# Two sequence halves in turn at every layer, the residual held whole, the next norm made inside the output projection

## The edit

The program is reordered so that each layer runs on the first half of the sequence and then on the second. The residual tile holds all 2048 tokens, and x comes in eight pieces of 256 tokens. While one half is in its output projection, the other half's rows are scaled into `hT` (the list `bg`); the reciprocal root is made by Ln and Exp on ScalarE, at a fixed place of the next input projection (`hooks`). The four first norms of the first half are issued ahead of the first input projection; the second half's squares are summed inside it. The tables for the spatial mixing are loaded per layer, and there are three weight slots in place of four. In layer A the v part no longer runs in two token halves; in the output projection both blocks of 512 tokens follow each other for each weight tile. The last output projection ends with two blocks of 256 tokens, and the results are stored from `x_sb` in smaller pieces.

The core of the diff (the arithmetic of both mixers is unchanged):

```diff
+PC = 256
+NPC = SEQ // PC
+PPP = T // PC
...
-NSLOT = 4
+NSLOT = 3
...
-        x_sb = sb("x_sb", [128, KD, T], F32)
+        x_sb = sb("x_sb", [128, KD, SEQ], F32)
...
-        rstd = [sb(f"rstd{i}", [128, TB], F32) for i in range(2)]
+        rstd = sb("rstd", [128, T], F32)
...
+        def load_wtile(idx, slot=None, split=False, after=()):
+            if slot is None:
+                slot = state["slot"]
+                state["slot"] = (slot + 1) % NSLOT
+            s = slot
+            more = ()
+            if s == NSLOT:
+                more = tuple(("v", k, i) for k in range(NTC) for i in range(4))
+            if split:
+                for hf in range(2):
+                    P.add("pool", lambda e, s=s, idx=idx, hf=hf: e.dma_start(
+                        out=wbuf[s][:, hf * 2048:(hf + 1) * 2048], in_=wt_d[idx][:, hf * 2048:(hf + 1) * 2048]),
+                        reads=tuple(after), writes=(("w", s, hf),) + more, dsem=("w", s, hf))
+            else:
+                P.add("pool", lambda e, s=s, idx=idx: e.dma_start(out=wbuf[s], in_=wt_d[idx]),
+                      reads=tuple(after), writes=wk(s) + more, dsem=("w", s))
             return s
 
...
+        def input_x(q, after=()):
+            P.add("sp", lambda e, q=q: e.dma_start(out=x_sb[:, :, q * PC:(q + 1) * PC], in_=x_d[:, q, :, :]),
+                  reads=tuple(after), writes=tuple(("x", k, q) for k in range(KD)), dsem=("ld", q))
...
+        def load_wsb(la):
+            P.add("sp", lambda e, la=la: e.dma_start(out=wsb[:, :], in_=wsb_d[la]), writes=(("wsb",), ("wsTm",)), dsem=("wsb",))
...
+        def rstd_from(b, t0, n):
+            r = rstd[:, t0 % T:t0 % T + n]
+            P.add("act", lambda e: e.activation(out=r, in_=banks[b][:, 0:n], func=AF.Ln, scale=1.0 / D, bias=eps_t[:, 0:1]),
+                  reads=(("bank", b), ("eps",)), writes=rs_keys(t0, n))
+            P.add("act", lambda e: e.activation(out=r, in_=r, func=AF.Exp, scale=-0.5),
+                  reads=rs_keys(t0, n), writes=rs_keys(t0, n))
+
+        def make_rstd(t0, n):
             b = next_bank()
+            a = (t0 // TB) % 2
+            o = t0 % TB
+            P.add("pe", lambda e: e.matmul(banks[b][:, 0:n], lhsT=ones_f[:, :].bitcast(F32R), rhs=acc[a][:, o:o + n].bitcast(F32R), start=True, stop=True),
+                  reads=(("acc", a, o // PC), ("acc", a, (o + n - 1) // PC), ("ones",)), writes=(("bank", b),))
+            rstd_from(b, t0, n)
...
+        def first_norm(q):
+            b = next_bank()
+            t0 = q * PC
+            h0 = (q % 2) * 2048
+            sv = sqb0[:, h0:h0 + 2048].rearrange("p (k t) -> p k t", k=KD)
+            kk = tuple(("y", (q % 2) * 2 + i, j) for i in range(2) for j in range(PPP))
+            for k0 in (0, 4):
+                P.add("act", lambda e, k0=k0: e.activation(out=sv[:, k0:k0 + 4, :], in_=x_sb[:, k0:k0 + 4, t0:t0 + PC], func=AF.Square),
+                      reads=tuple(("x", k, q) for k in range(k0, k0 + 4)), writes=(("sqb", q % 2, k0),) + kk)
+                for k in range(k0, k0 + 4):
+                    P.add("pe", lambda e, k=k: e.matmul(banks[b][:, 0:PC], lhsT=ones_bf[:, :], rhs=sv[:, k, :], start=(k == 0), stop=(k == KD - 1)),
+                          reads=(("sqb", q % 2, k0), ("onesb",)) + kk, writes=(("bank", b),))
+            rstd_from(b, t0, PC)
             for k in range(KD):
+                scale_h(0, k, t0, PC)
+
+        def scale_h(l, k, t0, n):
+            g = C_GN + l * 8 + k
+            h0 = t0 % T
+            P.add("dve", lambda e: e.scalar_tensor_tensor(
+                out=hT[:, k, h0:h0 + n], in0=x_sb[:, k, t0:t0 + n], scalar=cst[:, g:g + 1], in1=rstd[:, h0:h0 + n], op0=ALU.mult, op1=ALU.mult),
...
+        def out_block(s, dd, dmc, p, t0, n):
+            W = wbuf[s].rearrange("p (d k c) -> p d k c", d=2, k=KI)
+            b = next_bank()
+            g0 = p * T + t0
+            for k in range(KI):
+                P.add("pe", lambda e, k=k: e.matmul(banks[b][:, 0:n], lhsT=W[:, dd, k, :], rhs=y_sb[:, k, t0:t0 + n], start=(k == 0), stop=(k == KI - 1)),
+                      reads=wk(s) + yk(k, t0, n), writes=(("bank", b),))
+            P.add("dve", lambda e: e.tensor_tensor(out=x_sb[:, dmc, g0:g0 + n], in0=banks[b][:, 0:n], in1=x_sb[:, dmc, g0:g0 + n], op=ALU.add),
+                  reads=(("bank", b),) + xk(dmc, g0, n), writes=xk(dmc, g0, n))
+            sum_sq(g0, n, dmc)
...
+        def out_proj(base, p, bg):
+            for dp in range(4):
+                s = load_wtile(base + dp)
+                for dd in range(2):
+                    for tb in range(NTB):
+                        out_block(s, dd, 2 * dp + dd, p, tb * TB, TB)
+                        for _ in range(2):
+                            if bg:
+                                bg.pop(0)()
...
+        def out_proj_last(base, p):
             slots = []
+            finish = []
+            for bi, (t0, n) in enumerate(((0, TB), (TB, PC), (TB + PC, PC))):
                 for dp in range(4):
+                    if bi == 0:
+                        slots.append(load_wtile(base + dp, slot=(NSLOT if dp == 3 else None)))
                     for dd in range(2):
+                        out_block(slots[dp], dd, 2 * dp + dd, p, t0, n)
+                        if finish:
+                            finish.pop(0)()
+                g0 = p * T + t0
+                finish = [(lambda g0=g0, n=n: make_rstd(g0, n))]
+                for k0 in (0, 2, 4, 6):
+                    def fin(k0=k0, g0=g0, n=n):
+                        for k in (k0, k0 + 1):
+                            scale_out(k, g0, n)
+                        for q in pcs(g0, n):
+                            output_y(q, k0, k0 + 2)
+                    finish.append(fin)
+            for f in finish:
+                f()
+
+        def in_proj_a(l, base, p, hooks):
+            la = l // 2
...
+        def in_proj_a(l, base, p, hooks):
+            la = l // 2
+            for nb in range(4):
+                s = load_wtile(base + nb, split=True)
+                W = wbuf[s].rearrange("p (k c) -> p k c", k=KD)
+                for tc in range(NTC):
...
+                    for h in hooks.pop((nb, tc), ()):
+                        h()
...
+            P.add("act", lambda e: e.activation(out=rstdv[:, :], in_=ssvs[:, :], func=AF.Ln, scale=1.0 / DI, bias=eps_t[:, 0:1]),
+                  reads=(("ssvs",), ("eps",)), writes=(("rstdv",),))
+            P.add("act", lambda e: e.activation(out=rstdv[:, :], in_=rstdv[:, :], func=AF.Exp, scale=-0.5),
+                  reads=(("rstdv",),), writes=(("rstdv",),))
...
+        def in_proj_b(l, base, p, hooks):
+            lb = l // 2
+            unit = 0
+            for j in range(KI):
+                s = load_wtile(base + j)
...
+                    unit += 1
+                    for (bk, m) in ((bC, 1), (bX, 2), (bZ, 3), (bB, 0)):
+                        for k in range(KD):
+                            P.add("pe", lambda e, bk=bk, W=W, m=m, k=k, t0=t0: e.matmul(
+                                banks[bk][:, :], lhsT=W[:, m, k, :], rhs=hT[:, k, t0:t0 + TB], start=(k == 0), stop=(k == KD - 1)),
+                                reads=wk(s) + hk(k, t0, TB), writes=(("bank", bk),))
+                    for h in hooks.pop(("b", j, tb), ()):
+                        h()
+                    P.add("act", lambda e, j=j, ts=ts: e.activation(out=xcb[ts][:, 0:2], in_=halo[:, lb, j, :], func=AF.Copy),
+                          reads=(("halo", lb, j),), writes=(("xch", ts), ("wx", ts)))
...
+        input_x(0)
+        P.add("sp", lambda e: e.dma_start(out=cst[:, :], in_=cst_d[:, :]), writes=(("cst",),), dsem=("cst",))
+        for q in range(1, PPP):
+            input_x(q)
+        for q in range(PPP):
+            first_norm(q)
+
+        def second_norm(hooks):
+            hooks[(0, 7)] = [lambda: load_wsb(0), lambda: [input_x(q) for q in range(PPP, NPC)]]
+            at = [(1, t) for t in range(NTC)] + [(2, t) for t in range(NTC)]
+            todo = [(tb, k) for tb in range(NTB) for k in range(KD)]
+            for place, (tb, k) in zip(at, todo):
+                hooks[place] = [lambda tb=tb, k=k: sum_sq(T + tb * TB, TB, k)]
+            hooks[(3, 3)] = [lambda: make_rstd(T, TB), lambda: make_rstd(T + TB, TB)]
+
+        for l in layers:
+            for p in range(NPASS):
+                o = 1 - p
+                hooks = {}
+                first = l == 0 and p == 0
+                prev_last = l == layers[-1] and p == 1
+                if first:
+                    second_norm(hooks)
                 else:
+                    place = (0, 2) if l % 2 == 0 else ("b", 0, 0)
+                    hooks[place] = [lambda o=o: [make_rstd(o * T + tb * TB, TB) for tb in range(NTB)]]
+                    if prev_last:
+                        n = 0
+                        for tb in range(NTB):
+                            for k in range(KD):
+                                g0 = o * T + tb * TB
```

(78 more changed lines are left out.)

290 lines of the change are left out of this document (102 added, 188 removed).

## What the kernel has to compute

```python
def rmsnorm(x, g):
    y = x * lax.rsqrt(jnp.mean(x * x, axis=-1, keepdims=True) + EPS)
    return y * g

def mixer_a(h, w_in, v_norm_g, w_s, b_s, w_out):
    u, v, z = jnp.split(h @ w_in, 3, axis=-1)            # each (b, s, D_INNER)
    v = rmsnorm(v, v_norm_g)
    vc = v.reshape(b, s // CHUNK, CHUNK, A_GROUPS, D_INNER // A_GROUPS)
    ws = jnp.where(causal[None], w_s, 0)                 # (G, T, S), lower triangle
    mixed = jnp.einsum("gts,bnsgc->bntgc", ws, vc) + bias_per_position_and_group
    return (u * mixed.reshape(b, s, D_INNER) * jax.nn.silu(z)) @ w_out

def mixer_b(h, w_in, w_conv, w_out):
    bg, cg, xs, z = jnp.split(h @ w_in, 4, axis=-1)      # each (b, s, D_INNER)
    conv = causal_conv3(cg * xs, w_conv)                 # depthwise, along the sequence
    return (bg * conv * jax.nn.silu(z)) @ w_out

def reference(x, ...):
    for i in range(4):
        h = rmsnorm(x, norm_g[i])
        x = x + (mixer_a if i % 2 == 0 else mixer_b)(h, ...)
    return rmsnorm(x, final_g)
```

## The kernel as it stood

| what | before |
|---|---|
| time, median of 3 runs (lowest to highest) | 2111.23 us (2111.17 to 2178.82) |
| profiled execution: span of the slowest core | 2109.5 us |
| spans of the 8 cores in it | 2100.7 to 2109.5 us |
| TensorE busy, matmuls | 2048.8 us (97%), 9769 |
| VectorE busy | 1099.0 us (52%) |
| ScalarE busy | 635.2 us (30%) |
| chain that ended last, TensorE's share | 94% |
| moved by DMA, mean rate | 171.84 MB, 81 GB/s |

### Its profile

One profiled execution on the slowest core, in us unless ns is written; L12 is line 12 of the kernel. 1 busy time (PEld: TensorE's weight loads), 2 busy tenths in 40 slices (PEclk: granted clock), 3 DMA queues, 4 the chain that ended last, 5 costly groups with the idle time before them and its releaser, 6 DMA issues.

```text
span 2109.5 us, 27409 instructions; the slowest of 8 cores (2100.7 to 2109.5 us)
## 1 busy us (share of the span) xinstructions
PE 2048.8 (97%) x9769; PEld 934.1 (44%) x9769; DVE 1099.0 (52%) x1498; ACT 635.2 (30%) x1362; POOL 76.7 (4%) x148
## 2 busy tenths in 40 slices
PE   5999999999999999999979999999999999999996
PEld 1444444444444444444424444444444444444442
DVE  2366565554436566555453655655542564755545
ACT  3611133322541123332254113332316211333221
POOL 0000000000000000000000000000000000000000
PEclk8999999999999999999989999999999999999998
DMA  7634345442454344443545434443433542454432
GB/s 153 130 64 77 54 73 97 78 80 41 80 100 80 61 80 80 80 80 71 110 141 100 73 68 80 78 75 71 78 64 68 94 75 41 80 101 79 80 61 80
DMA packets 29540, 171.84 MB, mean 81 GB/s; under 512 B 2528, under 2 KB 2656, under 8 KB 10848
## 3 DMA queue, kind: packets, MB, share of 16 engines
q0 software_dynamic: 20736, 151.00, 40.6%
q1 hardware_dynamic: 8672, 19.09, 2.7%
HBM read 312.69 MB, written 8.39 MB: 152 GB/s over the span
## 4 chain that ended last, share of the span: by engine, by line
PE 94%; DVE 3%; DMA 2%; ACT 1%; issue 1%; DVEq 0%; SPq 0%; ACTq 0%; POOLq 0%
PE bank L412 42%; PE bank L375 21%; PE bank L307 19%; PE bank L334 10%; PE bank L381 1%; DMA wslot<-wt 1%; DVE rstd L275 1%; DVE v_sb L288 1%; DMA x_sb<-x 1%; DVE v_sb L312 0%; ACT sq L252 0%; PE bank L266 0%; DVE hT L288 0%; DVE acc L255 0%; PE bank L270 0%
## 5 line engine op out<-in xcount | busy, mean ns | idle before, releaser
L412 PE MATMUL bank<-hT,wslot 128*128 128x512 bf16 x4096 | 885.4, 379 | 0.0
L412 PEld LDWEIGHTS bank<-hT,wslot 128*128 128x128 bf16 x4096 | 400.5, 98 | 483.3 <-issue 1.0
L375 PE MATMUL bank<-hT,wslot 128*128 128x512 bf16 x2048 | 462.9, 379 | 0.0
L307 PE MATMUL bank<-y_sb,wslot 128*128 128x512 bf16 x2048 | 444.7, 379 | 0.0
L307 PEld LDWEIGHTS bank<-y_sb,wslot 128*128 128x128 bf16 x2048 | 199.7, 98 | 240.8 <-issue 2.1
L375 PEld LDWEIGHTS bank<-hT,wslot 128*128 128x128 bf16 x2048 | 195.2, 98 | 212.3
L334 PE MATMUL bank<-wslot,hT 128*128 128x512 bf16 x1024 | 234.3, 389 | 19.4 <-DVE hT L288 13.1
L420 DVE TENSOR_TENSOR xc<-bank,tm 128x512 f32<-128x512 f32 x128 | 88.4, 691 | 207.5 <-PE bank L412 207.5
L385 ACT ACTIVATE tsz<-bank 128x512 f32<-128x512 f32 x128 | 76.5, 597 | 379.6 <-PE bank L375 379.6
L387 DVE TENSOR_TENSOR tsz<-bank,tsz 128x512 f32<-128x512 f32 x128 | 88.5, 692 | 162.5 <-PE bank L375 155.3
L334 PEld LDWEIGHTS bank<-wslot,hT 128*128 128x128 bf16 x1024 | 101.1, 99 | 150.8 <-issue 37.7
(11 more groups left out here) (41 smaller groups left out, 940.5 us busy)
## 6 DMA issues: line engine op xcount, KB each, us to landing
wslot<-wt POOLq DMA_DIRECT2D x144, 1024.0 KB, 8.8
x_sb<-x SPq DMA_DIRECT2D x4, 2048.0 KB, 13.9
out<-v_sb SPq DMA_DIRECT2D x8, 1024.0 KB, 4.3
cst_sb<-cst SPq DMA_DIRECT2D x1, 2048.0 KB, 9.4
cst_sb<-cst SPq DMA_DIRECT2D x1, 212.0 KB, 2.7
```

What stands on the lines that cost most here:

```text
L307: P.add("pe", lambda e, b=b, W=W, dd=dd, k=k, tb=tb: e.matmul(banks[b][:, :], lhsT=W[:, dd, k, :], rhs=y_sb[:, k, tbs(tb)], start=(k == 0) ...
L375: P.add("pe", lambda e, bk=bk, W=W, jj=jj, m=m, k=k, tb=tb: e.matmul(banks[bk][:, :], lhsT=W[:, jj, m, k, :], rhs=hT[:, k, tbs(tb)], start ...
L412: P.add("pe", lambda e, bk=bk, W=W, m=m, k=k, tb=tb: e.matmul(banks[bk][:, :], lhsT=W[:, m, k, :], rhs=hT[:, k, tbs(tb)], start=(k == 0), ...
```

## A guess before measuring

The prediction took TensorE to bound the kernel, its matmuls kept: 2111 - 22 (border) - 7 (tail) + 3 (handovers) = 2085, less 2 us of smaller waits, gives 2083 us, range 2065 to 2103.

## Timing with the edit

The edit saved 0.57% of the run time.

| what | after |
|---|---|
| time, median of 6 runs | 2098.73 us (lowest 2098.37), before 2111.17 us |
| ratio to before, 95% interval | 0.9943 (0.9928 to 0.9958) |
| profiled execution: span of the slowest core | 2097.0 us (before 2109.5) |
| spans of the 8 cores in it | 2096.0 to 2097.0 us (before 2100.7 to 2109.5) |
| TensorE busy, matmuls | 2039.9 us (97%), 9907 |

The kernel became faster by 12.4 us (2111.17 - 2098.73), 0.6%. Runs in which one die showed a lower granted clock are left out of every ratio here.

The account below looks back on a forecast made before the run.

Parts of the forecast that it names:

- The border: Between the two sequence halves: each half's norm is prepared during the other half's projection, taking off about 22 us.
- The head: First 60 us: last x piece lands at about 30 us, projection starts at about 33; same loss within 5 us.
- its bad end: x beside weights holds the head to 50 us, 20 us of stalls behind; full banks cost 4 us per handover: 2130 us.
- The tail: End of kernel: half-wide last blocks, Ln and Exp for the 3.4 us reciprocal, smaller scaling and stores: 7 us off.
- The half blocks: In the tail, the last blocks half as wide: one part of the 7 us taken off there, not sized separately.
- The handovers: Seven points: two norms put 4.0 us on ScalarE ahead of bank copies; charged 0.5 us each, 3 us in all.
- Three weight slots: Weight loading: three slots suffice at 9.2 us a load; no cost charged.
- The smaller waits: Smaller waits, place not named: 2 us less, taking the sum from 2085 to 2083 us.

## Afterwards

### Why the prediction was right in its direction and wrong in its size

The forecast was 28 us less, 2083 us; measured was 12.4 us less, 2098.73 us. The main cause of the gain is the border between the two sequence halves; the main cause of what is missing is the head (the first 60 us, with the first loads and norms), where the first half's x now arrives late beside three weight tiles. With two of the three tiles held back until x had landed, and nothing else changed, the kernel took 2086.95 us, 11.8 us less.

- **The border was right.** Here, at 1050 to 1100 us, the kernel before waited for the second half's x and first norms. The forecast took 22 us off. In the trace these 50 us went from 133 matmuls, 16 of them with ones, to 233. Without the ones, 117 matmuls at the 4.80 per us of the undisturbed stretch are 24.4 us of work, so 25.6 us were lost. The kernel before without the second half's first norms took 2085.77 and 2093.85 us in two runs, against 2111.72 for the kernel before beside it: a ratio of 0.9896 (0.9870 to 0.9923).

- **The head is the step that failed.** The forecast said that 4 MB of x land at about 30 us, that the projections start at about 33 us, and that the loss is that of before within 5 us. The last piece of x landed at 38.5 us and the projections started at 46.2 us. In 60 us TensorE did 56 projection matmuls in place of 111: 55 at 4.80 per us are 11.5 us lost. The forecast named this case, x held beside the weights and a head of 50 us, but only as its bad end, and gave it nothing in its sum.

  Of the 13.2 us by which the projections were late against the forecast, 8.5 are the landing of x. The forecast took 13.9 us for 2 MB of x beside weights. That figure is the mean of a load of 11.2 us, with no weights under way, and one of 16.6 us beside a single tile: the kernel before made its first weight tile wait for x. The change dropped that order, so x shared with three tiles. From 10 to 28 us the two queues moved packet for packet, 722 of weights and 731 of x, but 2.63 MB of weights and only 0.75 MB of x. A tile of 1 MB in bf16 is read as 2 MB of f32: by the profile the whole kernel read 312.63 MB from HBM and moved 171.81. So 6.0 MB were read in these 18 us (2 x 2.63 + 0.75), 334 GB/s. An estimate at that rate: three tiles and 4 MB of x are 10.5 MB, 31 us of reading.

  The other 4.7 us are the norms in a row. From the last landing to the first projection the forecast had 3 us; it was 7.7. Each norm of 256 tokens took 5.5 us, and three of them lie between the landing of the second piece and the first projection, 30.8 to 46.2 us. With two tiles held back these same three norms led from 19.6 to 34.9 us, and the head then held 106 projection matmuls in its 60 us, nearly the 111 of before. A cheaper chain of norms was not tried by itself.

  The Trainium skill, page "DMA: Bandwidth & Descriptors", section "Specifications", gives about 358 GB/s as HBM's limit for one core; the 334 GB/s read here lie close below it, though from 30 to 32 us, with the weights through, x alone moved 0.74 MB, 370 GB/s. The same page, section "Queues, rings and completion order", says that an engine takes turns between its queues by whole packets. The records agree from 10 to 28 us, with 722 weight packets to 731 of x, and with x in runs of 2 KB 650 to 658. In the kernel before, beside a single tile in packets of 8 KB, they do not: 143 to 839 from 24 to 38 us.

- **What did not cause the late head.** Short runs of x cost x part of its share, but not the start: with pieces of 512 tokens and runs of 2 KB x moved 1.17 MB from 10 to 28 us in place of 0.75, yet the weights then took 3.4 us longer, all of the first half's x was there at 39.2 us in place of 38.5, and the kernel took 2101.05 us. The order on TensorE, all four norms ahead of the first projection, was not the fault either: with each norm just ahead of the two blocks that need it the kernel took 2107.26 us, since ScalarE then reached the next piece's squares only behind the evacuations of those blocks, and a piece took 13.5 us.

- **The tail was mis-sized.** The forecast took 7 us off; from the start of the last output projection to the end of the kernel the traces show 1.0 (74.85 to 73.83). What follows the last projection matmul fell from 19.2 to 10.0 us, 9.2 us less. But the projection itself grew by 8.2 us: TensorE waited 0.7 and 3.5 us in it for closing norms, 80 matmuls at a lower granted clock took 2.9 us more; the remaining 1.1 us were not traced. The half blocks, from which the forecast expected part of its gain, took it back: with one last block of 512 tokens the same stretch is 69.56 us, 5.3 less than before. That gain comes from the rest of the new ending (Ln and Exp in place of the reciprocal, smaller scalings and stores), whose parts were not taken apart. With the closing norms two blocks later and the halves kept it is 69.39 us. The times of these two kernels, 2097.07 and 2096.19 us, show less of it, since their projections also started 1.5 to 1.9 us later.

- **The handovers were about right.** At each of seven points two norms of one half are closed inside the input projection of the other. The forecast put 4.0 us on ScalarE at each and charged 3 us of waiting in all. In the trace ScalarE's pair of norms takes 3.9 us (514.15 to 518.06), and TensorE waits 1.1 us at each of the four handovers into layer B and not at those into layer A: 4.4 us. Three weight slots sufficed: TensorE never waits for a weight tile.

- **The smaller waits were right.** The forecast took 2 us off for them. Seven waits of 0.3 us each in the kernel before, six between 64 and 68 us and one at 1181 us, are gone.

- **The sum.** 25.6 - 11.5 + 1.0 - 4.4 + 2.0 = 12.7 us, against 12.4 measured. With the head's 11.5 us back it would be 24.2; the run with two tiles held back gave 24.8 (2111.72 - 2086.95).

What is open: why weights and x took turns one for one here and not beside the single tile of the kernel before. Weights in one piece per tile, as before, were not tried beside x, nor were longer runs of x together with weights held back.

### What to carry to other kernels

An overlap that removes a wait in the middle can be paid for at the start: list what is in flight before the first matmul, in bytes read, and let only the first weight tile go beside the input. A load's time from a trace holds for the traffic that was beside it; carry it over only with the same company, and look behind a median of two (13.9 us here was 11.2 and 16.6). Where a small norm stands between input and first matmul, price its whole chain over the engines times the number of pieces, and put the matmul that closes a sum well behind the last addend in TensorE's order: three blocks of 256 tokens behind it, in place of one, cut the waits in this tail from 4.2 to 1.3 us.

### What the runs showed that was not expected

- Finer interleaving made the head slower: norms between the projections cost 8.5 us against all norms first, with a granted clock of 0.62 from 52 to 59 us.
- A wait of 3.5 us in the tail cost 2.9 us more in the 80 matmuls behind it: the granted clock stood at 0.50, the 1.2 GHz level, from 2071.5 to 2076 us.
- Two full queues moved packet for packet, and so the larger packet took the larger share: from 10 to 28 us 722 packets of weights took 84% of the engines' time and 731 packets of x 19%; with runs of x twice as long it was 77% and 23%. When all of the first half's x was there hardly changed (39.2 us against 38.5).
- Half as wide last blocks lengthened the tail: 73.83 us from the start of the last output projection to the end, against 69.56 us with one block of 512 tokens.
